# Modulating the later tokens inside the projection's first runs, and loading local attention's first pair of heads during the projection

## What was changed

Start stage: only the first group of tokens is modulated there, after tile 12. The squares of the first weights no longer need the tokens' scale and follow tiles 8 to 11; the two roots are taken after tile 13; the loads and the pieces' products are reordered. Projection: in the first four runs each step k also modulates feature row k of the next chunk (k below 5 on VectorE, else on ScalarE); weights are split one run later, and their squares are spread over eight steps. Layer 0's q, k and gate of the first pair get buffers that live from the projection on; they are loaded in the first run of pass 5, and GpSimd clears their q. Local stage: only v of the first pair is loaded at its start, blocks 0 to 2 from ScalarE's queue and 3 to 8 from SyncE's.

```diff
+GAIN_DVE = 5
 class Modulation:
     def square_of(self, junk, w, p, k):
-        return self.nc.scalar.activation(junk, w, ACT.Square, scale=self.x_unit[:], accum_out=self.w_squares[:, p, k:k + 1])
+        return self.nc.scalar.activation(junk, w, ACT.Square, accum_out=self.w_squares[:, p, k:k + 1])
+    def root_of(self, into, total):
+        return self.nc.scalar.activation(into, total, ACT.Sqrt, bias=self.tiny[:], scale=1.0 / X_TOP ** 2)
+    def scale_weights(self, p, scaled):
+        self.nc.vector.reciprocal(self.w_scale[:, p:p + 1], self.root[:, p:p + 1]).then_inc(scaled, 1)
+        self.nc.vector.scalar_tensor_tensor(self.undo[:, p:p + 1], self.root[:, p:p + 1], self.m.factors[p], self.x_unit[:],
+                                            ALU.mult, ALU.mult).then_inc(scaled, 1)
+    def modulate(self, g, f):
+        t0, n = GROUP_TILES[g]
+        b, tokens = t0 // NT_S, self.m.hT[:, f, t0 * P:(t0 + n) * P]
+        gain, shift = self.m.gain[0][:, f, b:b + 1], self.m.shift[0][:, f, b:b + 1]
+        if f < GAIN_DVE:
+            return self.nc.vector.tensor_scalar(tokens, tokens, gain, shift, ALU.mult, ALU.add)
+        return self.nc.scalar.activation(tokens, tokens, ACT.Identity, bias=shift, scale=gain)
...
 def start_stage(nc, a, m, mod, first_w):
-    HALVES_BEFORE = {3: (0,), 4: (1,), 6: (2,), 7: (3,), 8: (4, 5), 9: (6,), 10: (7,)}
+    HALVES_BEFORE = {3: (0,), 4: (1, 2), 5: (3,), 7: (4,), 8: (5, 6), 9: (7,)}
-    KEPT_BEFORE = {6: 0, 8: 1, 9: 2, 11: 3}
-    GROUPS_AFTER = {12: (0, 1), 13: (2,), NT - 2: (3,), NT - 1: (4,)}
-    SCALED_BEFORE = {0: (0, 1), **{t: (t + 1,) for t in range(1, 8)}, 8: (9, 10), 9: (11, 12), 10: (13,), 11: (14,), 12: (15,),
-                     14: (16,), 15: (17,)}
-    SQUARES_AFTER = {t: (2 * t - 24, 2 * t - 23) for t in range(12, 16)}
+    KEPT_BEFORE = {5: 0, 7: 1, 9: 2, 10: 3}
+    SCALED_BEFORE = {0: (0, 1), 1: (2,), 2: (3,), 4: (4, 5), 5: (6,), 6: (7,), 7: (8,), 8: (9, 10), 9: (11,), 10: (12, 13), 11: (14,),
+                     12: (15, 16), 13: (17,)}
+    SQUARES_AFTER = {t: (2 * t - 16, 2 * t - 15) for t in range(8, 12)}
+    ROOTS_AFTER = 13
+    GAIN_AFTER = 12
...
             piece(0)
+            piece(1)
             tokens(1)
-            piece(1)
             piece(2)
-            tokens(2)
             sp.wait_ge(row_read, 1)
             sp.dma_start(m.t5_dram, t5_rel).then_inc(t5_kept, 16)
             piece(3)
+            tokens(2)
+            sp.dma_start(first_w[:], a["ev_w"][0]).then_inc(m.first_w_in, 16)
             tokens(3)
-            sp.dma_start(first_w[:], a["ev_w"][0]).then_inc(m.first_w_in, 16)
             tokens(4)
...
 def project_stage(nc, a, m, name, passes, late, first_w):
-    SPLIT_AT = 2
-    SQUARES_IN = {1: 1, **{NCH * (p - 2) + 4: p for p in range(2, len(passes))}}
-    TOTAL_IN = {n + (n > 1 and n % 3 == 0): p for n, p in SQUARES_IN.items()}
+    SPLIT_AT = 3
+    SQUARES_IN = {1: 1, **{NCH * (p - 1): p for p in range(2, len(passes))}}
+    TOTAL_IN = {n + 1 + ((n + 1) % 3 == 0): p for n, p in SQUARES_IN.items()}
...
+            def first_pair():
+                for n in (3 * NCH - 2, 3 * NCH - 1):
+                    sp.wait_ge(stored[n % 2], stores[n])
+                for h in range(2):
+                    rows = slice(h * HD, (h + 1) * HD)
+                    sp.dma_start(m.first_q[rows, :, h], m.na_q[0][rows].rearrange("p (u x) -> p u x", x=HD)).then_inc(m.ahead_in, 16)
+                sp.dma_start(m.first_k[:], m.na_k[0]).then_inc(m.ahead_in, 16)
+                sp.dma_start(m.first_g[:], m.na_g[0]).then_inc(m.first_g_in, 16)
...
+                if (p, c) == (len(passes) - 2, 0):
+                    first_pair()
...
+        @block.gpsimd
+        def _(pool):
+            for h in range(2):
+                nc.gpsimd.memset(m.first_q[HD * (1 - h):HD * (2 - h), :, h], 0.0).then_inc(m.first_cleared, 1)
...
+                if kind == "x" and 0 < n < NCH and k == 0:          # ScalarE, before the upper part of a chunk's first row
+                    act.wait_ge(gain_dve, GAIN_DVE * n)
+                    act.wait_ge(gain_act, (KT - GAIN_DVE) * n)
...
-                    if n in SQUARES_IN and k < KT // 2:
-                        squares(SQUARES_IN[n], 2 * k)
-                        squares(SQUARES_IN[n], 2 * k + 1)
+                    if n + 1 < NCH and k >= GAIN_DVE:
+                        mod.modulate(n + 1, k).then_inc(gain_act, 1)
+                    if n in SQUARES_IN:
+                        squares(SQUARES_IN[n], k)
...
+                    if n + 1 < NCH and k < GAIN_DVE:                # VectorE, after the lower part
+                        mod.modulate(n + 1, k).then_inc(gain_dve, 1)
...
 def local_stage(nc, a, m):
+        def load_first_values(queue, b0, b1, done):
+            for cb in range(4):
+                for r in range(4):
+                    off = (b0 * BAND + r * GRID_W + KEY_COL[cb]) * P
+                    queue.dma_start(v[0][r * KC:(r + 1) * KC, cb, b0:b1], dram_ap(m.na_v, off, [[P, KC], [BAND * P, b1 - b0], [1, P]]))\
+                         .then_inc(done, 16)
...
-            for pair in range(PB):
-                load(pair)
+            load_first_values(sp, V_SPLIT, NB, vg_in[0])
+            load(1)
...
         def _(act):
-            load_values(act, 0)
+            load_first_values(act, 0, V_SPLIT, first_v_in)
```

More of the change, by code:

```diff
@@ L181, in __init__ @@
         self.w_squares = sb("w_squares", [P, PASSES, KT])
-        self.root, self.inverse = sb("root", [P, PASSES]), sb("inverse", [P, PASSES])
+        self.root = sb("root", [P, PASSES])
         self.w_scale, self.undo = sb("w_scale", [P, PASSES]), sb("undo", [P, PASSES])
     def square_of(self, junk, w, p, k):
-        return self.nc.scalar.activation(junk, w, ACT.Square, scale=self.x_unit[:], accum_out=self.w_squares[:, p, k:k + 1])
+        return self.nc.scalar.activation(junk, w, ACT.Square, accum_out=self.w_squares[:, p, k:k + 1])
     def total_of(self, dst, p):
@@ L193, in total_of @@
         return last
-    def root_of(self, total, p):
-        return self.nc.scalar.activation(self.root[:, p:p + 1], total, ACT.Sqrt, bias=self.tiny[:], scale=1.0 / X_TOP ** 2)
+    def root_of(self, into, total):
[11 more added lines that the diff above has]
+        return self.nc.scalar.activation(tokens, tokens, ACT.Identity, bias=shift, scale=gain)
     def bias_of(self, n):
@@ L344, in start_stage @@
     act_until = np.cumsum([0] + [f < KT for f in ACT_FROM]).tolist()
-    ACT_GAIN_FROM = KT - 3
-    HALVES_BEFORE = {3: (0,), 4: (1,), 6: (2,), 7: (3,), 8: (4, 5), 9: (6,), 10: (7,)}
+    HALVES_BEFORE = {3: (0,), 4: (1, 2), 5: (3,), 7: (4,), 8: (5, 6), 9: (7,)}
     ROWS_BEFORE = {t: half // 2 for t, halves in HALVES_BEFORE.items() for half in halves if half % 2}
-    KEPT_BEFORE = {6: 0, 8: 1, 9: 2, 11: 3}
-    GROUPS_AFTER = {12: (0, 1), 13: (2,), NT - 2: (3,), NT - 1: (4,)}
-    SCALED_BEFORE = {0: (0, 1), **{t: (t + 1,) for t in range(1, 8)}, 8: (9, 10), 9: (11, 12), 10: (13,), 11: (14,), 12: (15,),
-                     14: (16,), 15: (17,)}
-    SQUARES_AFTER = {t: (2 * t - 24, 2 * t - 23) for t in range(12, 16)}
+    KEPT_BEFORE = {5: 0, 7: 1, 9: 2, 10: 3}
+    SCALED_BEFORE = {0: (0, 1), 1: (2,), 2: (3,), 4: (4, 5), 5: (6,), 6: (7,), 7: (8,), 8: (9, 10), 9: (11,), 10: (12, 13), 11: (14,),
+                     12: (15, 16), 13: (17,)}
+    XR = 3
+    BOUND_STEPS = 5
+    SQUARES_AFTER = {t: (2 * t - 16, 2 * t - 15) for t in range(8, 12)}
+    ROOTS_AFTER = 13
+    GAIN_AFTER = 12
     SPARE = 14 * P
-    XR = 3
-    BOUND_STEPS = 6
     with ExitStack() as ctx:
@@ L422, in _, with squares @@
         def _(act):
-            def squares(t):
+            def squares(t, position):
                 g, i = divmod(t, 4)
@@ L428, in squares @@
                     act.wait_ge(ss_done, t)
-                if t >= 16:
-                    act.wait_ge(squared, 4 if t == 16 else 6)
+                if position > min(SQUARES_AFTER):
+                    act.wait_ge(squared, sum(len(ks) for at, ks in SQUARES_AFTER.items() if at < position))
                 nc.scalar.activation(junk[:], x[:, g % XR, i], ACT.Square, accum_out=ss[:, t:t + 1]).then_inc(ss_done, 1)
@@ L437, in first_squares @@
                     act.wait_ge(m.first_w_in, 16)
-                    act.wait_ge(bounded, BOUND_STEPS - 1)
                 else:
@@ L448, in evacuate, with first_group @@
                     nc.scalar.activation(m.hT[:, ACT_FROM[t]:KT, t * P:(t + 1) * P], tp[t % 2][:, ACT_FROM[t]:KT], ACT.Copy).then_inc(raw_act, 1)
-            def modulate(g):
-                t0, n = GROUP_TILES[g]
+            def first_group():
                 act.wait_ge(piece_done, EARLY)
[L453 to L458, removed]
+                act.wait_ge(raw_act, act_until[4])
+                act.wait_ge(raw_dve, 4)
+                for f in range(GAIN_DVE, KT):
+                    mod.modulate(0, f)
             act.wait_ge(first_in, 16 * len(firsts))
```

(104 more changed lines are left out.)

## The program it belongs to

```python
def trunk(x, c, ada_w, ada_b, norm_g, ...):            # x: 2048 sample and 256 prompt tokens of 1024
    cs = jax.nn.silu(c)
    for i in range(DEPTH):                             # layer 0 even, layer 1 odd
        mod = (cs @ ada_w[i] + ada_b[i])[:, None, :]
        shift, scale, gate = jnp.split(mod, 3, axis=-1)
        h = rms_norm(x, norm_g[i]) * (1 + scale) + shift
        ...                                            # out = even_layer(h, ...) or odd_layer(h, ...)
        x = x + gate * out
    return rms_norm(x, final_g)

def even_layer(h, w_in, w_out, rpb, sink, t5_bias):
    u = h @ w_in
    qa, ka, va, qb, kb, vb, gate = jnp.split(u, ...)
    oa = neighbourhood_attention(qa, ka, va, rpb)      # 8 heads, window of 8 x 16 on a 64-wide grid
    ob = window_gqa(qb, kb, vb, sink, t5_bias)         # 8 heads, |i - j| <= 128
    o = jnp.concatenate([oa, ob], axis=-1) * jax.nn.silu(gate)
    return o @ w_out
```

## Baseline

| | before |
|---|---|
| time, median of 3 (lowest to highest) | 3550.86 us (3544.88 to 3551.71) |
| the profiled execution: time; span | 3547.25 us; 3545.5 us |
| granted TensorE clock, mean | 0.975 |
| busy, share of the span: TensorE, VectorE, ScalarE, GpSimd | 94%, 63%, 58%, 21% |
| first projection instruction; end of the last evacuation | 87.62 us; 761.62 us |

### One profiled run, no edit

How to read it: one execution, slowest core, us unless ns; L and a number is a source line. 1 busy time by engine, 2 the same in 40 slices (tenths; PEclk the granted TensorE clock), 3 DMA queues, 4 the chain that set the end, 5 groups by cost and what they waited for, 6 DMA issues and landing times. The chain is left out here.

```text
span 3545.5 us, 67008 instructions
## 1 busy us (share of the span) xinstructions
PE 3331.4 (94%) x27382; PEld 2220.1 (63%) x27382; DVE 2224.2 (63%) x4064; ACT 2061.4 (58%) x3281; POOL 739.6 (21%) x439
## 2 busy tenths in 40 slices
PE   6999999979999899789996899999999999999899
PEld 3444444448888678667774565556566655666687
DVE  5444454337777655564434678888878788787444
ACT  5545455446776522344445777777777777777511
POOL 0000000011000000000006644444444444444200
PEclk8999999989999999899997999999999999999999
DMA  5443232256746254203337311111112221111243
GB/s 227 163 87 139 95 107 78 68 121 138 145 110 127 77 158 129 78 23 132 125 116 181 92 39 39 42 38 38 39 39 53 47 48 38 39 39 56 89 138 107
DMA packets 342553, 322.95 MB, mean 91 GB/s; under 512 B 212519, under 2 KB 292399, under 8 KB 334791
## 3 DMA queue, kind: packets, MB, share of 16 engines
q1 hardware_dynamic: 328256, 308.15, 31.5%
q10 hardware_dynamic: 13991, 10.52, 1.4%
HBM read 207.04 MB, written 118.18 MB: 92 GB/s over the span
## 5 line engine op out<-in xcount | busy, mean ns | idle before, releaser
L2062 PE MATMUL ml_scores<-ml_q,ml_k 97*128 97x512 f16 (+1 forms) x3168 | 784.9, 376 | 5.1 <-DVE ml_turned L2337 5.1
L2271 DVE TENSOR_REDUCE ml_peaks<-ml_aux 128x1 f32<-128x512 f32 x1024 | 668.9, 685 | 112.2 <-PE ml_aux L2062 104.2
L2220 ACT ACTIVATE ml_p_hi<-ml_scores 128x1024 f16<-128x1024 f32 (+1 forms) x528 | 534.1, 1012 | 300.8 <-PE ml_scores L2062 292.8
L2039 POOL TENSOR_TENSOR ml_p_lo<-ml_p_f,ml_p_hi 128x1024 f16<-128x1024 f32 x256 | 545.2, 2130 | 715.6 <-ACT ml_p_f L2221 715.6
L2221 ACT ACTIVATE ml_p_f<-ml_scores 128x1024 f32<-128x1024 f32 (+1 forms) x528 | 530.9, 1005 | 0.0
L2062 PEld LDWEIGHTS ml_scores<-ml_q,ml_k 97*128 97x128 f16 x3168 | 293.2, 97 | 285.0 <-issue 7.9
L2062 PE MATMUL ml_aux<-ml_k,ml_q 96*128 96x512 f16 (+1 forms) x1056 | 399.3, 381 | 42.5 <-DVE ml_peaks L2271 34.6
L2293 DVE TENSOR_TENSOR ml_p_lo<-ml_p_f,ml_p_hi 128x1024 f16<-128x1024 f32 (+1 forms) x272 | 351.0, 1290 | 128.3 <-ACT ml_p_f L2221 121.3
L785 DVE SCALAR_TENSOR_TENSOR pr_x_lo<-hT,mod_x_scale,pr_x_hi 128x512 f16<-128x512 f32 (+1 forms) x280 | 193.8, 696 | 314.3 <-ACT pr_x_hi L759 313.4
L2158 PE MATMUL ml_out_ps<-ml_v,ml_p_hi 128*128 128x65 f16 x4096 | 381.2, 193 | 1.4
L2159 PE MATMUL ml_out_ps<-ml_v,ml_p_hi 128*128 128x64 f16 x4096 | 379.1, 191 | 0.0
(11 more groups left out here) (287 smaller groups left out, 5654.0 us busy)
## 6 DMA issues: line engine op xcount, KB each, us to landing
late_w<-in_ada_w SPq DMA_DIRECT2D x32, 512.0 KB, 3.8
pr_w_raw<-in_ev_w SPq DMA_DIRECT2D x6, 2048.0 KB, 9.2
o_raw<-mixT SPq DMA_DIRECT2D x18, 512.0 KB, 4.7
x<-o_x SPq DMA_DIRECT2D x18, 512.0 KB, 3.1
gate_rows<-gt_result SPq DMA_DIRECT2D x36, 256.0 KB, 2.8
v<-gt_heads SPq DMA_DIRECT2D x36, 256.0 KB, 2.0
ml_k<-k SPq DMA_DIRECT2D x16, 576.0 KB, 5.5
ml_v<-v SPq DMA_DIRECT2D x16, 576.0 KB, 5.5
```

Source lines behind the costliest of these rows:

```text
L2039: nc.gpsimd.tensor_tensor(p_lo[:, u % 3, 0:w], p_f[:, u % 2, 0:w], p_hi[:, u % 3, 0:w], ALU.subtract).then_inc(lo_pool, 1)
L2062: return nc.tensor.matmul(dst, lhsT, rhs, start=start, stop=stop)
L2220: nc.scalar.activation(p_hi[:, u % 3, 0:w], src[:, 0:w], ACT.Exp).then_inc(exp_done, 1)
L2271: nc.vector.reduce_max(peaks[:, 4 * t + c:4 * t + c + 1], src[:], AX.X).then_inc(peak_done, 1)
```

## Timing with the edit

Run time went down by 0.59%.

The changed kernel takes 3528.92 us (median of 4 runs, 3525.70 to 3531.43), the kernel before 3550.90 us (4 runs beside them). The ratio is 0.9941, with a 95% interval of 0.9929 to 0.9954: it is 22 us faster (16 to 25 us by that interval). The profiled execution took 3525.70 us, its span is 3523.9 us, 21.6 us shorter than before's.

The account below looks back on a forecast made before the run. ScalarE was taken to bound the start stage, TensorE the projection, the first loads the local stage. Gains 11 + 0 + 14 = 25 us, so 3551 - 25 = 3526 us, from 3514 to 3538.

Parts of the forecast that it names:

- 11 in the start stage: Start stage: of about 15 us taken out of ScalarE's busy stretch, 11 us come back before the projection's first instruction.
- 0 in the projection: Projection: TensorE is the limit, so modulation of under 3 us per run of about 20 us on either engine hides; 0 us.
- 14 in the local stage: Head of the local stage: bound by its first loads; the first weighted sum comes at about 778 us, not 792.27; 14 us gained.
- a third of v would land soon on a freer queue: Local stage: with q, k and gate there, a third of v lands about 12 us after the stage begins at 764 us.
- 8 us of modulation leave ScalarE's busy stretch: Start stage: four of five modulation groups, nine ScalarE instructions and three half as wide, move out; about 8 us.
- 7 us of squares of the first weights go ahead of it: Start stage: the eight squares of the first weights move ahead of ScalarE's busy stretch; about 7 us.
- some 4 us are lost again because the last tokens land later: Start stage: piece 3 and the first weights pass the queue first, tiles 12 to 17 follow; not all 15 us return.
- ScalarE bounds the stage up to the projection's first instruction: Start stage, 60 to 87.62 us: ScalarE is the limit, busy 19.45 of 20 us, while the loads are over.
- The way to a slower kernel: About 3560 us if modulation and chunk waits hold ScalarE back and first-pair loads stall pass 5; chance of slower 0.02.
- The later splitting of the weights: Projection: splitting weights a run later was taken to cost 0 us.

## Looking back

### Why the prediction was right

**The sum was right, and its larger term is shown.** The forecast was 25 us: 11 in the start stage, 0 in the projection and 14 in the local stage; measured are 22 us. The main cause is the head of local attention: with the loads of the first pair's q, k and gate and of v put back as they were, and the rest of the change kept, the gain falls from 22 us to 0.21% of 3551 us, about 7.5 us, and the stretch of the local stage, from the projection's last evacuation to the stage's last product, is 456.6 us (before 456.1, changed 442.6). Forecast were 14 us; the stretch gives 13.5. That the whole came so near is in part luck: of the 21.6 us between the two traces, 2.4 us lie in later stages that are the same in both, so the change itself gave 19.2 us there, and most of what is missing from the 25 us is missing in the start stage.

**Why those loads cost 14 us was only half told.** The prediction said that with q, k and the gate there early, a third of v would land soon on a freer queue. Their absence from the head of the stage helps only while nothing takes their place: with v issued whole and the second pair's loads beginning beside it, ScalarE's 16 issues took 16.05 us instead of 7.60, and 10.9 of the 13.5 us were lost (453.5 us). Two things delayed that first weighted sum: ScalarE, held by its issues until 773.1 us, began its exponentials late, and then v itself was awaited 3.90 us longer. With the second pair made to wait for v, one queue for all of v did as well as two (441.7 us), so taking only a third first, from a queue of its own, was not the point. The other way round, with q, k and gate still loaded at the head but v moved ahead of most of them, 5.7 of the 13.5 us came (450.4 us). What is shown is this: for the full gain v must have the transfers to itself, and q and k must be there when the stage begins. What the gate's early loading is worth was not tried by itself.

**The start stage was mis-sized: 11 us forecast, 6.4 measured (6.4 to 8.3 over five traces).** The step was a sum: 8 us of modulation leave ScalarE's busy stretch, 7 us of squares of the first weights go ahead of it, and some 4 us are lost again because the last tokens land later. Only the first term showed. With only the modulation put back into the start stage, the projection's first instruction returned to 87.57 us (before 87.62, changed 81.19, and 79.36 to 80.96 in four more traces with the changed start stage), so the modulation, with VectorE's share of it, is the whole gain; the two engines' shares were not parted. The squares did not get ahead of the stretch. ScalarE idles 5.98 us until 52.23 us, waiting for TensorE, although the loads are over by about 49 us: the program puts the squares behind the copy that ScalarE waits for. They follow from 52.73 to 65.1 us, inside the stretch that ends at 72.9. Without seven of the eight the projection begins at 75.08 us, so they still cost 4 to 6 us there. And the later landing took nothing that can be seen: ScalarE's last wait for tokens ends at 42.04 us, ahead of that idle time. That ScalarE bounds the stage up to the projection's first instruction was not quite so either: before, it waited 2.94 us for TensorE until 85.57 us, and after the change 4.97 and 2.69 us, while TensorE and VectorE finished the last tiles.

**The projection was taken at 0, and the modulation costs nothing there that can be seen.** Moved to its first four runs are 8 us of ScalarE's modulation and VectorE's share of it (15 instructions of 0.54 us and five half as wide). The stage takes 674.7 us against 674.0, TensorE's waits in it 19.4 us against 20.5, and with the modulation put back into the start stage it took 675.7 us, no less. The kind of the waits changed (fewer for the split tokens, 10.0 against 17.7 us; more for evacuations, 9.4 against 2.8). Neither the modulation nor the first pair's loads did that: with either put back alone, the waits for evacuations stayed at 13.0 and 11.1 us. The later splitting of the weights was not tried by itself, and for it 0 holds only to within a few us: in the seven traces that have it the stage takes 673.5 to 681.5 us, and in five of them ScalarE waits 3.9 to 6.3 us for a store of the first pass's result, which it does neither in the trace before nor in the changed kernel's.

**The way to a slower kernel did not come.** A forecast of about 3560 us was given for the case that the waits at each chunk and the first pair's loads ahead of pass 5's stores stall the projection by more than 25 us; all waits of TensorE in the projection together are 19.4 us, no more than before.

### What to carry to other kernels

Read the head of a stage as a race between transfers: ask what is in transfer beside the one load that the first unit waits for, and keep later loads behind it, since freeing the queue was worth little here (2.6 of 13.5 us) when the next load filled the gap. Work moved to an engine with free time in a stage that another engine bounds cost nothing that could be seen here; its worth was what it took from the stage that it left. When work is moved "ahead" of a busy stretch, check that the engine has a gap there and that the engine's program order lets the work run in it; otherwise it only stands at the front of the same stretch.

### What was not expected of the hardware

**Issuing slows with what is in transfer.** The same 16 issues of v on ScalarE take 7.97 us with nothing beside them and 16.05 us beside the second pair's loads, and the median time from issue to landing is 4.7 and 10.7 us. ScalarE does nothing else meanwhile (its next instruction starts at 773.14 us, when the 16.05 us are over), so a load issued there delays the first exponential as well as the data. This holds in the changed kernel too: VectorE has the first biased scores by 762.1 us, ScalarE issues until 766.1 us, and TensorE then waits 5.60 us for the first probabilities but only 1.00 us for v. Issuing v from an engine with nothing else to do was not tried. The Trainium skill, "DMA: Bandwidth & Descriptors", section "Queues, rings and completion order", says that each DMA engine serves the queue rows it has work for in turn; the slower landing agrees with that.

**A clearing on GpSimd holds VectorE up.** In the projection's first step one modulation on VectorE takes 2.21 us beside GpSimd's two memsets of the first pair's q (2.20 us in the five other traces that have both there), the later ones 0.54 us. First GpSimd's timeline, then VectorE's, of the changed kernel:

```profile
81.11 4.08 POOL L722 MEMSET lc_q<- 64x2304 f32 x2 [80.67 <-POOLq L377]
```

```profile
83.27 2.21 DVE L212 TENSOR_SCALAR hT<-hT,gain,shift 128x512 f32<-128x512 f32 x1
...
86.71 0.54 DVE L212 TENSOR_SCALAR hT<-hT,gain,shift 128x512 f32<-128x512 f32 x1
```

It ends at 85.48 us, just after the memsets (85.19 us; spans on GpSimd are rough). The Trainium skill, "SBUF — State Buffer", section "Who interferes with whom", says that VectorE in its two-port mode and GpSimd take one pair of ports for a whole instruction and the second waits; the trace agrees on the waiting, while that this instruction runs in that mode is not shown by it. It costs nothing here: TensorE has its first operands by then and multiplies without a gap from 83.41 to 106.2 us.
